# Two-layer hybrid decoder on eight cores: when weight buffers in shared memory are freed, six buffers of roped keys, and the last tile of x stored in four parts

## The edit

It has three parts. (1) The first slab that goes to `far` or `away` no longer waits for a slab. It waits for the last use of the memory beneath: for `far` the last step of the second norm (`h_act`, `h_dve`), for `away` the last read of `xT` by the first norm (`nrm_t`), in layer 1 also the stores of x that cover channels 0 to 3. Both pairs are open two slabs and one slab earlier in the order. (2) The buffers `kb` of roped keys are six, not two. (3) The last column tile of x is stored in `x_keep` in four parts of four channels, each as soon as its sums are there, where it was one store after the last; whoever waited for that store now waits for all parts (`all_kept`).

```diff
-    home, before = [], []
+    home, before, when = [], [], {}
...
         if key in [("gu", 0, 0), ("gu", 1, 0)]:
-            inside[NS:NS + FAR] = [s] * FAR
+            inside[NS:NS + FAR] = [("far", l)] * FAR
+            when["far", l] = s - 1
         elif key in [("kv", 0, 0), ("kv", 1, 0)]:
-            inside[NS + FAR:] = [s] * FAR
-        elif SLAB["gu", l, 2] <= s < SLAB["dn", l, 9, 0]:
+            inside[NS + FAR:] = [("away", l)] * FAR
+            when["away", l] = s - 1
+        if SLAB["gu", l, 0] <= s < SLAB["dn", l, 9, 0]:
             homes = range(NS + FAR)
-        elif SLAB["kv", l, 0] < s < SLAB["u", l, 0]:
+        elif SLAB["kv", l, 0] <= s < SLAB["u", l, 0]:
             homes = list(range(NS)) + [NS + FAR, NS + FAR + 1]
...
-            q = min(homes, key=lambda i: -1 if inside[i] is None else noted["order", inside[i]])
+            q = min(homes, key=lambda i: -1 if inside[i] is None else noted["order", when.get(inside[i], inside[i])])
...
     def pool_slab(s):
-        if before[s] is not None:
+        if before[s] in [("far", 0), ("far", 1)]:
+            nm = (before[s][1], 1)
+            pool.wait_ge(*at("h_act", (nm, 2, 3)))
+            pool.wait_ge(*at("h_dve", (nm, 2, 3)))
+        elif before[s] == ("away", 0):
+            pool.wait_ge(*at("nrm_t", ((0, 0), 3, 7)))
+        elif before[s] == ("away", 1):
+            pool.wait_ge(*at("nrm_t", ((1, 0), 2, 0)))
+            for part in ("x_kept0", "x_kept1", "x_kept2"):
+                pool.wait_ge(*at(part))
+        elif before[s] is not None:
             pool.wait_ge(*(at(*noted["done", before[s]]) if noted is not None else at("ada_mm", 0)))
-        if home[s] >= NS + FAR and before[s] == SLAB["kv", 1, 0]:
-            pool.wait_ge(*at("x_kept", 2))
         pool.dma_start(out=ring[home[s]][:, :], in_=w_all[s]).then_inc(T.sem("slab%d_in" % home[s]), 16)
+
+    def all_kept(engine):
+        for part in ("x_kept0", "x_kept1", "x_kept2"):
+            engine.wait_ge(*at(part))
+        engine.wait_ge(*at("x_kept3", 3))
...
-        kb = [mem("kb%d" % i, [128, 128], BF16) for i in range(2)]
+        kb = [mem("kb%d" % i, [128, 128], BF16) for i in range(KB)]
...
-                                       in_=kb[n % 2][0:R, i * 64:(i + 1) * 64], identity=ident[0:R, 0:R])
+                                       in_=kb[n % KB][0:R, i * 64:(i + 1) * 64], identity=ident[0:R, 0:R])
...
-            if n >= 2:
-                dve.wait_ge(*at("k_tr", (l, p, n - 2)))
+            if n >= KB:
+                dve.wait_ge(*at("k_tr", (l, p, n - KB)))
             elif p:
-                dve.wait_ge(*at("k_tr", (l, p - 1, len(kvs) - 2 + n)))
-            dst = kb[n % 2][0:R, :]
+                dve.wait_ge(*at("k_tr", (l, p - 1, kb_last(n))))
+            dst = kb[n % KB][0:R, :]
...
-                for ti, (a, z) in enumerate(tiles):
+                for ti, (a, z) in enumerate(tiles[:2]):
                     a = max(a, LAYER[1]["o0"])
-                    sp.wait_ge(*at("x_s2", (l, "dn", 10, 3)) if ti == 2 else at("down_add", (l, 10, 15, ti)))
+                    sp.wait_ge(*at("down_add", (l, 10, 15, ti)))
                     sp.dma_start(out=x_keep[:, :, xc(a):xc(z)], in_=xT[:, :, xc(a):xc(z)]).then_inc(
-                        *up("x_kept", ti, 16))
+                        *up("x_kept%d" % ti, None, 16))
+                a, z = tiles[2]
+                for c4 in range(4):
+                    sp.wait_ge(*at("x_s2", (l, "dn", 10, c4)))
+                    sp.dma_start(out=x_keep[:, 4 * c4:4 * c4 + 4, xc(a):xc(z)],
+                                 in_=xT[:, 4 * c4:4 * c4 + 4, xc(a):xc(z)]).then_inc(
+                        *(up("x_kept3", c4, 16) if c4 else up("x_kept2", None, 16)))
```

More of the change, by code:

```diff
@@ L27 @@
 FAR = 2
+KB = 6
 REGION = 48000
@@ L739, in rows, with kb_last @@
             return 8 if b == "small" else 128
+        def kb_last(n):
+            return max(k for k in range(len(kvs)) if k % KB == n % KB)
         def pe_kv(p, n):
@@ L996, in act_exp @@
                 elif l:
-                    act.wait_ge(*at("x_kept", 2))
+                    all_kept(act)
                 for hh in range(4):
@@ L1316, in sp_side @@
             if l:
-                sp.wait_ge(*at("x_kept", 2))
+                all_kept(sp)
             sp.dma_start(out=M["gain"][:, :], in_=gain_d[l:l + 1, :].to_broadcast([128, 1024])).then_inc(*up("gain_in", l, 16))
```

## The computation

```python
def block(x, c, pos, kv_cache, conv_prev, w_ada, b_ada, ...):
    mod = jax.nn.silu(c) @ w_ada + b_ada
    sh1, sc1, gt1, sh2, sc2, gt2 = ...
    h = rms_norm(x, g1) * (1 + sc1) + sh1
    q, k, v, gu, gv = jnp.split(h @ w_in, [...], axis=-1)
    q, k = rope(q, pos), rope(k, pos)
    attn = sliding-window attention of q, k, v with sinks
    u, gvn = jax.nn.gelu(gu), rms_norm(jax.nn.gelu(gv), gm_gain)
    gm = chunk_spatial_gate(u, gvn, gm_ws, gm_bs)
    x = x + gt1 * (jnp.concatenate([attn, gm], axis=-1) @ w_out)
    h2 = rms_norm(x, g2) * (1 + sc2) + sh2
    f, conv_state = conv_ffn(h2, conv_prev, w_gate, w_up, conv_w, conv_b, w_down)
    return x + gt2 * f, ...
```

## Baseline

| | before |
|---|---|
| median of 3 runs | 3233.58 us (3229.47 to 3233.78) |
| the profiled execution's own time | 3245.05 us |
| its span, slowest core (7) | 3243.9 us |
| spans of all cores | 3215.8 to 3243.9 us |
| TensorE (PE) busy | 3016.2 us, 93% |
| VectorE (DVE), ScalarE (ACT) busy | 1755.0 us, 904.5 us |
| chain that ended last | PE 86%, DMA 6%, ACT 3% |
| longest wait of PE in total | 113.3 us over 17 times, for slabs in `ring` at the matmuls of L302 |

### Profiler output for the unedited kernel

One profiled execution on the slowest core, in us unless ns is written; L12 is line 12 of the kernel. 1 busy time (PEld: TensorE's weight loads), 2 busy tenths in 40 slices (PEclk: granted clock), 3 DMA queues, 4 the chain that ended last, 5 costly groups with the idle time before them and its releaser, 6 DMA issues.

```text
span 3243.9 us, 59683 instructions; the slowest of 8 cores (3215.8 to 3243.9 us)
## 1 busy us (share of the span) xinstructions
PE 3016.2 (93%) x22212; PEld 1862.7 (57%) x22212; DVE 1755.0 (54%) x4096; ACT 904.5 (28%) x1921; POOL 148.7 (5%) x285
## 2 busy tenths in 40 slices
PE   2299988999999999999999799899999999999996
PEld 1255445656666666666665454466666666666664
DVE  0646653574555555555544576546555555555546
ACT  2236661052111111111113477613411111111124
POOL 0000000000000000000000000000000000000000
PEclk7588999999999999999999999999999999999998
DMA  9954359837856666657664811283783344444334
GB/s 230 171 94 82 58 83 207 180 69 123 141 102 117 107 115 115 106 105 125 107 120 96 165 26 33 38 198 53 139 152 71 73 79 79 79 79 78 71 61 106
DMA packets 59880, 343.44 MB, mean 106 GB/s; under 512 B 5544, under 2 KB 20168, under 8 KB 23760
## 3 DMA queue, kind: packets, MB, share of 16 engines
q0 software_dynamic: 40208, 286.64, 50.6%
q1 hardware_dynamic: 19392, 52.99, 5.6%
HBM read 607.30 MB, written 21.01 MB: 194 GB/s over the span
## 4 chain that ended last, share of the span: by engine, by line
PE 86%; DMA 6%; ACT 3%; issue 2%; DVE 2%; another core or an unknown queue 0%; DVEq 0%; ACTq 0%; POOL 0%; SPq 0%; POOLq 0%
PE P L1661 20%; PE P L1673 20%; PE P L1624 16%; PE P L1372 7%; PE P L926 5%; DMA ring<-w_all 4%; PE P L1645 3%; PE P L662 3%; PE P L788 2%; PE P L756 2%; PE P L302 2%; DMA xT<-x 1%; DMA away<-w_all 1%; PE P L366 1%; ACT L1000 1%
## 5 line engine op out<-in xcount | busy, mean ns | idle before, releaser
L1340 DVE SCALAR_TENSOR_TENSOR xT<-P,modT,xT 128x386 f32<-128x386 f32 (+5 forms) x1152 | 682.8, 596 | 548.0 <-PE P L1624 378.0
L1719 ACT ACTIVATE c<-P,table_s 128x386 f32<-128x386 f32 (+3 forms) x264 | 172.2, 654 | 1171.4 <-PE P L1661 1171.4
L1624 PE MATMUL P<-gT,ring 128*128 128x386 bf16 (+2 forms) x2688 | 470.7, 317 | 0.0
L1661 PE MATMUL P<-hT,ring 128*128 128x388 bf16 (+2 forms) x2688 | 443.2, 320 | 0.0
L1673 PE MATMUL P<-hT,ring 128*128 128x386 bf16 (+2 forms) x2688 | 437.8, 317 | 0.0
L1624 PEld LDWEIGHTS P<-gT,ring 128*128 128x128 bf16 x2688 | 261.5, 97 | 154.6
L1661 PEld LDWEIGHTS P<-hT,ring 128*128 128x128 bf16 x2688 | 262.2, 98 | 153.1 <-issue 2.3
L1673 PEld LDWEIGHTS P<-hT,ring 128*128 128x128 bf16 x2688 | 262.1, 98 | 152.7
L1768 DVE TENSOR_TENSOR gT<-c,P 128x386 bf16<-128x386 f32 (+2 forms) x264 | 141.0, 535 | 369.6 <-PE P L1673 336.2
L1661 PE MATMUL P<-hT,far 128*128 128x388 bf16 (+2 forms) x1536 | 254.8, 319 | 0.0
L1673 PE MATMUL P<-hT,far 128*128 128x386 bf16 (+2 forms) x1536 | 253.6, 318 | 0.0
(11 more groups left out here) (200 smaller groups left out, 3139.4 us busy)
## 6 DMA issues: line engine op xcount, KB each, us to landing
ring<-w_all POOLq DMA_DIRECT2D x199, 1024.0 KB, 12.9
far<-w_all POOLq DMA_DIRECT2D x59, 1024.0 KB, 11.4
away<-w_all POOLq DMA_DIRECT2D x14, 1024.0 KB, 9.5
xT<-x SPq DMA_DIRECT2D x4, 2320.0 KB, 45.6
xT<-x SPq DMA_DIRECT2D x2, 4060.0 KB, 24.1
x_keep<-xT SPq DMA_DIRECT2D x2, 3088.0 KB, 22.1
y<-xT SPq DMA_DIRECT2D x8, 686.0 KB, 4.5
xT<-x_keep SPq DMA_DIRECT2D x1, 3605.0 KB, 14.6
```

The costliest lines, as they stand in the source:

```text
L1340: ins = dve.scalar_tensor_tensor(out=xT[:, m, xc(a):xc(a) + p], in0=bank[b][:, 0:p], scalar=modT[:, l, gate + m, 0:1], in1=xT[:, m, xc(a): ...
L1624: ins = pe.matmul(bank[b][:, 0:z - a], v[:, k, (m % 8) * 128:(m % 8 + 1) * 128], gT[g % 2][:, k, fw(a):fw(z)], start=(k == 0), stop=(k == 3))
L1661: ins = pe.matmul(bank[b][:, 0:z - a + 2], v[:, k, :], hT[:, k, hc(a) - 2:hc(z)], start=(k == 0), stop=(k == NCH - 1))
L1719: act.activation(out=ring_c(fc, ti)[:, 0:p], in_=bank[b][:, 0:p], func=AF.Identity, bias=tab("cb", l * 44 + fc, l * 44 + fc + 1), scale=ta ...
```

## A guess before measuring

TensorE was taken to set the time, so the gain is what leaves its waits: 5 + 6 + 2 + 2.7, nearly 16 us, giving 3218 us, expected between 3208 and 3229 us.

## Measured

New time over old: 0.9948, so faster.

The changed kernel takes 3217.30 us in the median (3233.58 before), a ratio of 0.9948 with a 95% interval of 0.9933 to 0.9963: 12 to 22 us less.

The account below looks back on a forecast made before the run.

Parts of the forecast that it names:

- In layer 0 the wait of 2.7 us for the modulation slab goes: Layer 0: the early release frees a ring buffer for the modulation slab, whose wait of 2.7 us goes.
- Layer 1 gives 13 us: Start of layer 1's mixing part: 5 us from key buffers, 6 from earlier slabs, 2 from fewer slow matmuls.
- 5 for the six key buffers: Layer 1's start: ropes run while queries are projected; waits of 4.7 and 1.6 us shrink to about 1.
- 6 for the slabs of the gate's v: Layer 1: two slabs, sent for at about 1813.5 us, arrive before TensorE asks; waits of 3.2 and 2.8 us go.
- 2 for the clock: Layer 1: fewer matmuls run slowly after a wait, such as sixteen taking 3.35 us; estimated gain 2 us.
- The slabs are sent for when the norm has read x: Layer 1: slabs for the gate's v sent for at about 1813.5 us, after the norm's last read, not 1843.81 us.
- The strongest other side: Layer 1: early stores of x share transfer engines with first key and query slabs; some 20 us late gives 3238 us.
- The warning that waits would come back further down: Further down, in the softmax: returning waits would eat part of the gain; no size given.
- The far buffers give nothing: The far buffers open earlier too, but TensorE waits for no weights there: no gain.

## Review

### Why the prediction was right, and where its steps were not

The forecast was 3218 us (3208 to 3229), the measured time 3217.30 us. The sum held because two of its terms were wrong in opposite directions, and that it came so close is luck. The two stretches that the change shortens add up to 14.8 us (7.9 in layer 0, 6.9 in layer 1), but in the profiled pair the median span of the cores at the full clock fell by only 9 us: the first key matmul came 2.5 us later, and from the first matmul of u in layer 1 to the end it took 1172.5 us and not 1170.1 us. Other kernels with the early slabs start the first key matmul as early as before (148.9 to 150.4 us on one chip), and take 1168.7 to 1172.3 us for that last part, so neither difference is put down to the change.

**The main cause** is the early opening of the two weight buffers in the memory of x. With that part of the change (and the equally early, idle, opening of the other pair) and neither of the two others, cores at the full clock took 12.5 us less than the kernel before on the same chip, and the whole change 14.2 us less. With the opening of these two buffers alone undone and all else of the change kept, it was only 4.9 us less (on another chip).

**"In layer 0 the wait of 2.7 us for the modulation slab goes" was too small: layer 0 gave 8.** The stretch from TensorE's first matmul of the gate's v to its first of u fell from 254.2 to 246.3 us (medians of cores at the full clock), and with the early opening alone it is 245.2 us. The step named the right wait, but I had read its size on core 7, whose clock stood at 0.81 from 185 us on: it came late to its slabs and so waited little. I also gave layer 0 nothing for a second wait just before, for a slab of the gate's v, and nothing for slow matmuls behind the waits. The two waits together took 3.8 to 6.1 us on the four cores at the full clock and 2.1 to 3.5 us on the four others. On core 1, which waited longest, PE before the change waited 2.1 us for a slab of the gate's v and 4.0 us for the modulation slab, and the matmuls behind them were slow. Three lines each from the timeline of PE on core 1, first before and then after (L788 and L808 are the same matmuls, L845 and L865 too, L302 and L318 too):

```profile
203.20 1.00 PE L302 MATMUL P<-scT,away 128*128 128x5 bf16 x32 [4.04 <-DMA away<-w_all]
204.13 0.61 PE L845 MATMUL P<-KT,qT 64*128 64x256 bf16 x4
...
207.01 4.41 PE L788 MATMUL P<-ring,hT 128*128 128x512 bf16 x16
```

```profile
196.37 0.96 PE L318 MATMUL P<-scT,ring 128*128 128x5 bf16 x32
197.29 0.39 PE L865 MATMUL P<-KT,qT 64*128 64x256 bf16 x4
...
198.92 3.62 PE L808 MATMUL P<-ring,hT 128*128 128x512 bf16 x16
```

The same matmuls take 0.61 and 4.41 us behind the wait, and 0.39 and 3.62 us without one. From the first matmul of the gate's v (191.31 us before, 190.84 us after) to the end of these query matmuls core 1 takes 20.1 us before and 11.7 us after. Of these 8.4 us, 6.1 are the two waits, and the other 2.3 are such slow matmuls.

**"Layer 1 gives 13 us" (5 for the six key buffers, 6 for the slabs of the gate's v, 2 for the clock) was too large: it gave 7.** From layer 1's first key matmul to its first matmul of u TensorE took 267.3 us before and 260.4 us after.

- *The six buffers did what was said, in their place.* The wait for copies of V fell from 6.3 to 3.0 us on core 7, and the stretch from the first keys to the gate's v is 39.0 us with six buffers and 44.6 us with two, all else of the change kept. But up to u the kernel with two buffers takes 260.8 us, the same. Beside the early slabs and the four stores the gain is given back. It is not lost everywhere: with six buffers and the slabs sent for as late as before, the stretch up to u took 263.1 us (two cores), 4.2 us under the kernel before.
- *"The slabs are sent for when the norm has read x" failed.* The memory is also the source of stores of x. The change itself has GpSimd wait for those of channels 0 to 3, but the prediction gave that wait no time. On four of the eight cores (7 among them) GpSimd waited for the store, on core 7 until 17 us after the norm's read, and PE's wait for the second slab of the gate's v stayed, at 3.0 us on core 7.
- *The stores held ScalarE too, on all eight cores* (9.3 to 13.5 us). The buffers for V of the second pass lie further up in the same memory and need all of x stored. On the four cores where GpSimd sent for the slabs at the norm's read, PE then waited 2.6 to 4.0 us behind ScalarE; on the other four it did not. On core 0 after, ScalarE's longest wait from 1770 to 1830 us, what ScalarE did next, and what PE waited for (timelines):

```profile
ACT V L1081 <- DMA x_keep<-xT: 12.2, 1, 12.2
```

```profile
1820.11 0.28 ACT L1081 ACTIVATE V<-P 128x128 bf16<-128x128 f32 x1 [12.23 <-DMA x_keep<-xT]
1820.28 0.59 ACT L1033 ACTIVATE qT<-P 128x512 bf16<-128x512 bf16 x1
```

```profile
1821.44 0.40 PE L865 MATMUL P<-KT,qT 64*128 64x256 bf16 x4 [2.74 <-ACT qT L1033]
```

PE had transposed these queries by 1813.27 us, but ScalarE takes its instructions in order: their copy ran at 1820.28 us, right behind the copy of V, and PE stood behind both. Before the change ScalarE had no such wait: the slabs came after the stores. With the stores reordered so that the slabs were sent for at the norm's read on all eight cores, ScalarE waited 13.7 to 15.5 us and PE 4.2 to 6.0 us behind it, and the stretch up to u took 263.3 us.

- *The four parts of the store give nothing, and with six buffers they seem to cost some 2 us.* With the last tile stored in one piece and all else kept, no ScalarE wait for a store is left, and layer 1 up to u takes 258.1 us, against 260.4 us (260.1 us in a second execution of the changed kernel, with two of its cores at 257 us). These are single executions on different chips, and the kernels' times do not show the difference. With two buffers the parts make no difference (260.8 us with four and with one): TensorE comes 5 us later, when the stores have landed on all but one core. A first part that lands early opens the memory to the slabs, and these then share the DMA engines with the three parts behind it. DMA of core 0 after, the slabs' queue (q0) and the stores' (q1) from 1775 to 1800 us (packets, MB, share), and issues from 1750 to 1825 us (count, KB each, median us to landing):

```profile
q0 software_dynamic: 473, 3.46, 91.3%
q1 hardware_dynamic: 485, 0.72, 9.2%
```

```profile
ring<-w_all POOLq DMA_DIRECT2D x5, 1024.0 KB, 17.2
x_keep<-xT SPq DMA_DIRECT2D x4, 772.0 KB, 40.7
away<-w_all POOLq DMA_DIRECT2D x2, 1024.0 KB, 22.6
```

A part of 772 KB takes 40.7 us to land (its wait behind earlier stores included) beside slabs of 1,024 KB that take 17.2 and 22.6 us. In these 25 us the two queues sent nearly as many packets, but the slabs' carried 7.3 KB on average and the stores' 1.5 KB, so the stores moved 0.72 MB. With the last tile in one piece the stores' queue had the engines of core 0 to itself from 1783 to 1793 us, and moved 2.01 MB in those 10 us. The Trainium skill says in "DMA: Bandwidth & Descriptors", section "Queues, rings and completion order", that each DMA engine takes turns between queues packet by packet. The trace agrees with that: 473 and 485 packets here, 502 and 502 on core 7 in the same 25 us. No run here changed the packets' size.

**The strongest other side, that the early stores make layer 1's first key and query slabs late (3238 us), did not come.** PE waited 0.5 us at one query matmul on core 7, and 1.1 us on the core where it waited longest. The stores and slabs did collide, but the stores were the ones that lost. The warning that waits would come back further down was right in kind: they came back at the copy of the queries.

**"The far buffers give nothing" held:** the channel part of layer 0, up to its last down matmuls, takes 1015.0 us before and 1014.7 us after.

Left open: in the changed kernel's first profile the first key matmul of layer 0 starts 1 to 3 us later (medians of each half of the cores 149.4 and 149.8 us before, 150.7 and 152.4 us after). In the other kernels that keep the early slabs its median is 148.9 to 150.4 us on one chip and 153.1 to 153.4 us on another, so the start moves with the chip or the execution; no run isolates more. With one store and six buffers a wait of 1.1 to 3.4 us for a slab of the gate's v is left on the cores at the full clock; taking it away was not tried.

### What to carry to other kernels

When a buffer lies in memory that is lent out, list all that still reads it, stores too, and take the last of them for the release; then ask who else waits for the same store, since slabs that start sooner compete with it, and a store with smaller packets gets the smaller share. A wait that is taken out is only gained if the next resource on the path is there earlier too: here six key buffers brought TensorE 5 us sooner to a stage that the stores of x held, and 5 us went again there. Read the size of a wait on a core whose clock is that of the others: a core that is slow before the wait shows too small a wait.

### What the runs showed of the hardware

The granted clock can stay at one middle value for long on some cores while PE is busy. Windows of core 7 before, then of core 1 before (the last three figures: PEclk, DMA share, GB/s):

```profile
220.00:240.00 20.00, 20.00 (x162) 10.20 (x159) 13.69 (x42) 11.52 (x29) 1.05 (x2) 0.81 0.34 63
```

```profile
200.00:212.00 12.00, 8.80 (x67) 3.91 (x68) 6.51 (x19) 5.09 (x19) 0.53 (x1) 0.72 0.56 111
220.00:240.00 20.00, 19.89 (x166) 10.81 (x163) 15.62 (x48) 14.47 (x44) 0.53 (x1) 1.00 0.56 106
```

0.81 lies between the two levels of 1.2 and 2.4 GHz; windows of 2 us from 220 to 230 us on core 7 all show 0.81 too. PE was as busy on both cores, and the stretch from the gate's v to u took 269.9 us on core 7 and 254.3 us on core 1. The low clock came on pairs of neighbouring cores: on cores 4 to 7 here, on cores 2 and 3 alone when the last tile of x was stored in one piece. What brings it on, no run shows. After a wait of 4.0 us the clock of core 1 was lower for a short time only: 0.72 from 200 to 212 us, and 1.00 from 220 us.
